# Two tap products for the first convolution unit, pauses of GpSimd at first taps, later LayerNorm and SiLU slots

**Profiler page.** The page is one execution under the profiler, slowest core; times in us unless marked ns, Lnnn a source line. Parts: engine busy times, 40 slices in busy tenths (PEclk is TensorE's granted clock), DMA queues, the critical chain, the costliest instruction groups (busy, mean ns, idle before and its releaser), DMA issues. The chain is left out here.

```text
span 1032.9 us, 12319 instructions
## 1 busy us (share of the span) xinstructions
PE 1005.7 (97%) x4589; PEld 832.8 (81%) x4589; DVE 717.9 (70%) x939; ACT 428.0 (41%) x643; POOL 398.1 (39%) x288
## 2 busy tenths in 40 slices
PE   7999999999989999999999999999999999999997
PEld 6888877788878888888888888888788888878886
DVE  4699999986698664764765665664579686675454
ACT  6734417614354333333333333323445444453333
POOL 3446868731155444454454354441000000033192
PEclk9999999999999999999999999999999999999999
DMA  7421201562203431432432333313999787614112
GB/s 247 134 82 41 82 0 62 207 201 82 102 29 88 150 102 58 146 102 70 135 102 80 125 102 101 103 62 129 375 394 312 235 284 236 194 51 163 62 62 81
DMA packets 103500, 138.76 MB, mean 134 GB/s; under 512 B 6114, under 2 KB 60914, under 8 KB 103442
## 3 DMA queue, kind: packets, MB, share of 16 engines
q1 hardware_dynamic: 103442, 137.99, 39.7%
HBM read 105.20 MB, written 32.77 MB: 134 GB/s over the span
## 5 line engine op out<-in xcount | busy, mean ns | idle before, releaser
L592 POOL TENSOR_SCALAR ss<-ss 128x1 f32<-128x1 f32 x39 | 15.2, 390 | 346.8 <-ACT junk L829 341.1
L1717 DVE SCALAR_TENSOR_TENSOR ps<-resid,convw,ps 128x512 f32<-128x512 f32 x186 | 124.8, 747 | 0.0
L1260 PE MATMUL ps<-ring_hi,ring_lo 128*128 128x512 f32 x308 | 120.4, 391 | 3.5 <-DVE ring_lo L1638 3.5
L1262 PE MATMUL ps<-ring_hi 128*128 128x512 f32 x308 | 119.9, 389 | 0.0
L1261 PE MATMUL ps<-ring_lo,ring_hi 128*128 128x512 f32 x308 | 119.9, 389 | 0.0
L1260 PE MATMUL ps<-act_hi,bs_lo 128*128 128x512 f32 x240 | 93.6, 390 | 0.0
L1262 PE MATMUL ps<-act_hi,bs_hi 128*128 128x512 f32 x240 | 93.4, 389 | 0.0
L1261 PE MATMUL ps<-act_lo,bs_hi 128*128 128x512 f32 x240 | 93.4, 389 | 0.0
L814 ACT ACTIVATE ring_hi<-raw 128x512 fp32r<-128x512 f32 x89 | 51.9, 626 | 67.0 <-PE ps L1262 64.7
L598 POOL TENSOR_TENSOR wc_lo<-raw_b,wc_hi 128x1024 fp32r<-128x1024 f32 x22 | 60.2, 2736 | 48.5 <-ACT wc_hi L814 48.5
L1638 DVE TENSOR_TENSOR ring_lo<-raw,ring_hi 128x512 fp32r<-128x512 f32 x89 | 58.0, 688 | 25.7 <-ACT ring_hi L814 25.6
(11 more groups left out here) (204 smaller groups left out, 2661.0 us busy)
## 6 DMA issues: line engine op xcount, KB each, us to landing
raw<-in_w_gate_up SPq DMA_DIRECT2D x44, 512.0 KB, 5.2
raw<-in_scratch SPq DMA_DIRECT2D x52, 256.0 KB, 3.3
raw<-in_w_down SPq DMA_DIRECT2D x52, 256.0 KB, 4.0
in_scratch<-in_s SPq DMA_DIRECT2D x44, 256.0 KB, 2.7
in_scratch<-gtmp SPq DMA_DIRECT2D x33, 256.0 KB, 2.3
keep<-in_w_down SPq DMA_DIRECT2D x32, 256.0 KB, 4.4
keep<-in_scratch SPq DMA_DIRECT2D x25, 256.0 KB, 3.7
resid<-in_x SPq DMA_DIRECT2D x8, 512.0 KB, 7.9
```

What stands on the lines that cost most here:

```text
L592: pool.tensor_scalar(ss[:, n:n + 1], ss[:, n:n + 1], 1.0 / D, EPS, ALU.mult, ALU.add)\
L1260: pe.matmul(dst, w_lo_, m_hi, start=start, stop=False, skip_group_check=onto)
L1262: return pe.matmul(dst, w_hi_, m_hi, start=False, stop=stop, skip_group_check=onto)
L1717: dve.scalar_tensor_tensor(out=conv_c if k == last_odd else acc, in0=u_all[:, c, k + h * BANK:k + (h + 1) * BANK], scalar=convw[:, c * 32 ...
```

**Timings so far.**

- median of 3 runs: 1035.48 us (1035.28 to 1036.68)
- profiled execution, its own time: 1034.7 us
- span of the profiled execution: 1032.9 us
- TensorE (PE) busy: 1005.7 us, 97%
- VectorE (DVE) busy: 717.9 us, 70%
- ScalarE (ACT) busy: 428.0 us, 41%
- GpSimd (POOL) busy: 398.1 us, 39%
- L1717, the taps on VectorE: 186 taps on PSUM of 747 ns, 124.8 us

**Reference program.**

```python
z = h @ w_in[i]
a = z[..., :C_CONV]
b = z[..., C_CONV:2 * C_CONV]
v = z[..., 2 * C_CONV:]
u = a * jax.nn.sigmoid(b)
u = causal_depthwise_conv(u, conv_w[i], conv_b[i])
u = jax.nn.silu(layernorm(u, ln_g[i], ln_b[i]))
q = multiscale_pool(v, pool_w[i], pool_scale[i])
mix = jnp.concatenate([u, q], axis=-1)
x = x + mix @ w_out[i]
```

**Patch.** Unit 0 has two products of ScalarE instead of six, so that GpSimd sums nothing for it and VectorE adds 29 taps instead of 25. The waits on taps_sum count one less. A new function unit_begun(j) makes GpSimd wait until VectorE has done the first two taps of unit j; it is called for units 0 to 6. ScalarE copies the turned tiles 6 and 7 ahead of unit 0's products, and its later list is reordered. VectorE's slots for LayerNorm and SiLU have other tap numbers.

```diff
--- before.py
+++ after.py
@@ -295,7 +295,7 @@
         Q_AFTER = (4, 5, 6, 7)
         UNIT_C = (0, 1, 2, 3, 2, 3, 0, 1)
 
-        OWN = (6, 6, 6, 6, 4, 4, 4, 2)
+        OWN = (2, 6, 6, 6, 4, 4, 4, 2)
 
         def ops_before(j):
 
@@ -643,28 +643,34 @@
                 pool.wait_ge(taps_in, j + 1)
                 if j < KC:
                     pool.tensor_tensor(scr[:, 2, :], scr[:, 2, :], wide[:, 0, HEADPAD:], ALU.add).then_inc(taps_more, 1)
-                    pool.wait_ge(taps_more, j + 1)
+                    pool.wait_ge(taps_more, j)
                 pool.tensor_tensor(gain[:, :], gain[:, :], scr[:, 2, :], ALU.add).then_inc(taps_sum, 1)
+
+            def unit_begun(j):
+                pool.wait_ge(taps_done, ops_before(j) + 2)
 
             def p_low(k):
                 pool.wait_ge(p_copied, 2 * (k + 1))
                 lo(bs_lo[:, k, :], wide[:, 1, HEADPAD:], bs_hi[:, k, :], p_lo_ok)
 
             gate_u(0)
-            sum_taps(0)
+            unit_begun(0)
             gate_u(1)
             pool.wait_ge(w_lo, S_B + 2)
             for m in range(2, 4):
                 split_cols(m, S_B + m + 1, bs_hi, bs_lo)
             sum_taps(1)
             gate_u(2)
+            unit_begun(1)
             gate_u(3)
             sum_taps(2)
             gate_u(4)
+            unit_begun(2)
             p_low(0)
             sum_taps(3)
             gate_u(5)
             p_low(1)
+            unit_begun(3)
             for r in range(KP):
                 split_row(raw_b, r, bs_hi[:, 2 + r, :], bs_lo[:, 2 + r, :], S_PLE + r + 1)
             gate_u(6)
@@ -672,6 +678,7 @@
                 split_cols(V_STRIPE[s], S_V + s + 1, at=s)
             sum_taps(KC)
             gate_u(7)
+            unit_begun(KC)
             for s in range(2, 4):
                 split_cols(V_STRIPE[s], S_V + s + 1, at=s)
 
@@ -698,6 +705,8 @@
                 pool.tensor_tensor(first, first, head[:, g, 0:2 << g], ALU.mult).then_inc(head_ok, 1)
                 pool.wait_ge(head_ok, s + 1)
                 pool.wait_ge(wv_ok, s + 1)
+                if s == 2:
+                    unit_begun(6)
                 pool.tensor_tensor(scr[:, s % 2, :], src[:, HEADPAD:], scr[:, s % 2, :], ALU.subtract)\
                     .then_inc(pooled_ok, 1)
                 pool.wait_ge(pooled_ok, s + 1)
@@ -715,13 +724,14 @@
                 split_row(raw, 3 - j, ws_hi[:, j, :], ws_lo[:, j, :], S_WOQ + j + 1)
 
             window(0)
+            sum_taps(5)
             ln_rs(2, HT)
-            sum_taps(5)
+            unit_begun(5)
             pooled_low(0)
             window(1)
             sum_taps(6)
+            pooled_low(1)
             window(2)
-            pooled_low(1)
             pool.wait_ge(pw_hi_ok, 1)
             lo(act_lo[:, 2, BANK:2 * BANK], pw_raw[:, :], act_hi[:, 2, BANK:2 * BANK], pw_lo_ok)
             window(3)
@@ -903,9 +913,9 @@
             evac_ab(0)
             for m in range(2):
                 split_cols(m, 2 * DMA, bs_hi)
-            first_taps(0)
             turned_hi(6, 0)
             turned_hi(7, 0)
+            first_taps(0)
             evac_ab(1)
             for m in range(2, 4):
                 split_cols(m, 2 * DMA, bs_hi)
@@ -990,10 +1000,11 @@
             first_taps(6)
             evac_v(2)
             window_v(2)
+            pooled_high(1)
             scale_shift(0)
             scale_shift(1)
             evac_v(3)
-            pooled_high(1)
+            window_v(3)
             mix_high(0)
             mix_high(1)
             act.wait_ge(pw_in, DMA)
@@ -1002,11 +1013,10 @@
             evac_e(1)
             scale_shift(2)
             scale_shift(3)
+            first_taps(7)
             evac_e(2)
             mix_high(2)
             mix_high(3)
-            first_taps(7)
-            window_v(3)
             pooled_high(2)
             evac_e(3)
             evac_e(4)
@@ -1704,7 +1714,7 @@
                 h, c, before = j // KC, UNIT_C[j], ops_before(j)
                 conv_c = conv_o[:, c, h * BANK:(h + 1) * BANK]
                 if OWN[j] > 2:
-                    dve.wait_ge(taps_sum, j + 1)
+                    dve.wait_ge(taps_sum, j)
                 else:
                     dve.wait_ge(taps_in, j + 1)
                 if j:
@@ -1791,12 +1801,12 @@
 
             for j in range(KC):
                 convolve(j, {})
-            convolve(4, {9: lambda: ln_stats(range(0, 2)), 15: lambda: ln_scale(range(0, 2)),
-                         24: lambda: ln_stats(range(2, 4))})
-            convolve(5, {4: lambda: ln_scale(range(2, 4)), 15: silu_0, 20: mix_low_0})
-            convolve(6, {0: silu_2, 3: mix_low_2, 9: lambda: q_low(0), 14: lambda: q_low(1),
-                         18: lambda: q_low(2), 22: lambda: q_low(3)})
-            convolve(7, {})
+            convolve(4, {13: lambda: ln_stats(range(0, 2)), 19: lambda: ln_scale(range(0, 2)),
+                         25: lambda: ln_stats(range(2, 4))})
+            convolve(5, {3: lambda: ln_scale(range(2, 4)), 23: silu_0, 26: mix_low_0})
+            convolve(6, {9: silu_2, 13: mix_low_2, 17: lambda: q_low(0), 21: lambda: q_low(1),
+                         25: lambda: q_low(2)})
+            convolve(7, {3: lambda: q_low(3)})
             add_x(0)
             add_x(1)
             ln_stats(range(HT, TT))
```

**After the run.** Run time went down by 0.52%.

| | before | after |
|---|---|---|
| median | 1035.38 us (6 runs, 1033.59 to 1036.68) | 1030.24 us (6 runs, 1028.41 to 1031.23) |
| profiled execution, its own time | 1034.7 us | 1031.23 us |
| its span | 1032.9 us | 1029.2 us |
| TensorE busy | 1005.7 us | 1002.9 us |
| VectorE, taps on PSUM | 186, 124.8 us | 190, 127.3 us |

The ratio of the times is 0.9948, with a 95% interval of 0.9938 to 0.9958: 5.1 us faster, where 4.5 us were forecast.

The account below looks back on a forecast made before the run. TensorE, busy 97% of the span, bounds the kernel. Two waits of 1.8 and 2.3 us and 1.7 us of low clock make 5.8 us, less 1.3 us given back: 4.5 us, so 1031.0 us, likely 1028.8 to 1034.3 us.

Parts of the forecast that it names:

- The early start: Unit 0 begins about 5 us earlier, its four added taps cost 2.6 us; unit 4 begins some 8 us earlier.
- What the pauses save: First two taps: 3.1 us in unit 0, 1 in unit 1, 1.9 in unit 3, 3.7 in unit 5.
- The part given back: Before the first pooling product, a new TensorE stall of 1 to 2 us for SiLU low parts, taken as 1.3 us.
- The strongest way to slower: At first pooling product, late SiLU low parts stall TensorE over 6 us, clock halves, near 1038 us; chance slower 0.05.

**Why the prediction was right, and where its steps were off.**

The prediction was 1031.0 us, from 1028.8 to 1034.3, and the kernel took 1030.24 us against 1035.38.

**The main cause: VectorE's tap chain runs ahead.** TensorE stood still for 1.8 and 2.3 us because VectorE's LayerNorm scaling came late, and behind the second wait the granted clock fell to half, 1.2 GHz, for some 3.4 us, which lost 1.7 us of TensorE's time. After the change unit 4 of the convolution begins at 116.05 us instead of 124.42, both waits are gone and the clock stays at full speed there: at the same product TensorE is 6.2 us ahead, where the prediction summed 5.8. Either half of the change takes the waits away almost by itself. With GpSimd's pauses alone the kernel took 1030.98 us, with the two products for unit 0 alone 1031.38 us, against 1034.98 us of the kernel before on the same chip. The two gains, 4.0 and 3.6 us, do not add up, because what they remove is the same 5.8 us.

**The early start was sized right.** The prediction had unit 0 begin about 5 us and unit 4 some 8 us earlier; they measured 5.0 and 8.4 us. Unit 5's first taps fell from 5.17 to 1.42 us, as forecast.

**What the pauses save depends on the early start.** The prediction said that the pauses save 3.1 us in unit 0, 1 us in unit 1 and 1.9 us in unit 3, and added unit 0's early start. Against the kernel before, each of these pairs did fall to 1.42 us, and the sum came out. But in units 0 and 1 either part does it alone. With all pauses taken out of the new kernel those pairs still took 1.42 us: in unit 0 GpSimd has nothing to sum any more, and in unit 1 the earlier start had moved the taps off GpSimd's work. What the pauses save in the new kernel is in units 3 (5.14 to 1.42 us), 4 (2.29 to 1.42) and 5 (4.87 to 1.42), some 8 us. In unit 3 they save twice what the old profile showed, where the pair took 3.34 us: bringing the chain forward moved it deeper into GpSimd's work.

**The part given back was foreseen; two more terms were not, and they cancel.** The prediction expected a new stall of 1 to 2 us before the first pooling product, for the low parts of the last two SiLU tiles, and took 1.3 us. TensorE waited 2.0 us there, 1.8 more than before. It came there at 174.4 us and the tiles ended at 176.25, each some 1.5 us before the time forecast, so the difference held. Two terms were missing. At the pooling groups behind it TensorE won 1.2 us; a wait of 0.5 us for VectorE there is gone, and the restarts are quicker. Then it lost 1.1 us on the last output weights: their transfer let ScalarE's copy start 3.5 us earlier, and TensorE ran further ahead than that. So the lead was 4.5 us behind the changed stretch, just the forecast, and that it fits so well is partly luck: 6.2 - 1.8 + 1.2 - 1.1 in place of 5.8 - 1.3. The spans of the two profiled executions differ by 3.7 us, since the FFN, which the change does not touch, took 0.8 us longer; the medians differ by 5.1 us. Single executions of one kernel spread over 3 to 5 us, so the times alone can't tell 4.5 from 5.1 us.

**The strongest way to slower was real, but its cause was the wrong way round.** The prediction named late SiLU low parts with a stall of over 6 us and a halved clock as that way, near 1038 us, and GpSimd's pauses among the reasons. In fact the pauses prevent it. The kernel after without its pauses took 1037.14 us, slightly more than the kernel before (ratio 1.0016): TensorE waited 2.4 us for the first pair of SiLU tiles, lost 1.7 us to the low clock behind it and waited 2.3 us for the second pair. With the early start and the pauses in place, the later slots of LayerNorm and SiLU bring nothing that shows. With the old tap numbers put back and all else as after, the kernel took 1029.77 us, which can't be told from the kernel after (ratios to before of 0.9945 and 0.9948). Two things were not tried: the later slots alone in the kernel before, and the reordered lists of ScalarE and GpSimd by themselves. With pauses or unit 0's products alone the later lists were the old ones, and most of the gain was there.

**Why first taps collide.** Each of the first two taps reads two tensors from SBUF, each later tap one from SBUF and one from PSUM. With GpSimd at work a pair took up to 5.18 us, while 21 later taps took 13.91 us, 0.66 us apart, whether GpSimd worked or not. The Trainium skill, page "SBUF — State Buffer", section "Who interferes with whom", says that a VectorE instruction with two SBUF inputs contends with a GpSimd instruction that reads SBUF, and calls the ports that the two engines share an exclusive lock. The traces agree: in the kernel after without pauses the pair of unit 3 began at 100.17 us and ended at 105.31, just behind two subtractions of GpSimd that ran from 99.55 to 104.76 us.

**What to carry to other kernels.**

Where one engine paces a side chain, look for its instructions that read two SBUF operands, and keep GpSimd's long work off just those moments: in the kernel after GpSimd stood still for 0.3 to 4.5 us ahead of the five instructions that a pause released, and up to 3.7 us for a pair came back on the chain. It cost where GpSimd had to wait 8.97 us: TensorE then waited 3.1 us for it. Sum the gain only up to the waits that the chain causes on the engine that sets the end; two changes that remove the same waits are worth little more than one (4.0 and 3.6 us alone, 5.1 us together). Moving small steps to later places in the chain is safe only while its lead is there, so test the move without what gives the lead: without the pauses the kernel was no faster than before.

**What the runs showed of the hardware that I had not expected.**

- The length of a wait of TensorE does not tell whether its clock falls. Before, the clock fell behind a wait of 2.3 us, and in the kernel after without pauses behind one of 2.4 us (0.89, 0.50 and 0.76 in three stretches of 2 us). With the pauses alone TensorE stood still for 3.1 us and the clock stayed at 1.00; so it did in the kernel after behind 2.0 us. One difference stands in the traces: both waits with a fall ended in eight turns of tiles (the clock fell at 158.5 us, with the turns from 157.88 us on, and at 171.6 us, with turns from 170.12 us on), the other two in products. A wait of 1.8 us ahead of eight turns, in the kernel before, left the clock at 1.00. Whether the turns matter was not tested.
- Bringing a chain forward can make its collisions longer with the same instructions: the first taps of unit 3 took 3.34 us in the kernel before, and 4.88 us with unit 0's early start alone.
